# K slabs multiplied beside the first batch's scores, V slabs beside the second's, convolution and prompt heads four quarters later

**Profile.** One profiled execution on the slowest core, in us unless ns is written; L12 is line 12 of the kernel. 1 busy time (PEld: TensorE's weight loads), 2 busy tenths in 40 slices (PEclk: granted clock), 3 DMA queues, 4 the chain that ended last, 5 costly groups with the idle time before them and its releaser, 6 DMA issues.

```text
span 2709.5 us, 49989 instructions
## 1 busy us (share of the span) xinstructions
PE 2611.9 (96%) x20082; PEld 2542.3 (94%) x20082; DVE 1497.4 (55%) x2082; ACT 942.0 (35%) x1075; POOL 354.3 (13%) x630
## 2 busy tenths in 40 slices
PE   7999999999999999988887899999999999999997
PEld 7999999999999999977775899999999999999997
DVE  5555555555555644467786345555555555555655
ACT  5222322223222332354555433222222222222433
POOL 2000000000000120066865010000000000000323
PEclk9999999999999999999999999999999999999998
DMA  5444444444444455799999844444444444444342
GB/s 231 156 143 152 155 141 153 146 149 154 145 149 152 142 185 200 284 377 365 377 375 382 305 155 144 152 150 145 155 147 147 154 142 153 151 143 155 140 145 81
DMA packets 92112, 506.37 MB, mean 187 GB/s; under 512 B 10401, under 2 KB 10402, under 8 KB 51298
## 3 DMA queue, kind: packets, MB, share of 16 engines
q1 hardware_dynamic: 90866, 496.59, 50.5%
q0 software_dynamic: 1136, 8.32, 0.9%
HBM read 495.63 MB, written 9.23 MB: 186 GB/s over the span
## 4 chain that ended last, share of the span: by engine, by line
PE 89%; DMA 3%; ACT 2%; SPq 2%; issue 2%; POOL 1%; DVE 1%; POOLq 0%; DVEq 0%; ACTq 0%
PE bank L1589 26%; PE bank L1590 26%; PE bank L1591 26%; PE bank L1675 2%; PE bank L1677 2%; PE bank L1676 2%; DMA raw<-k_pool 2%; PE bank L1715 1%; PE bank L1764 1%; SPq L427 1%; POOL ssq L518 1%; SPq L422 1%; PE bank L1741 1%; ACT x_hi L666 1%; DMA raw<-v_pool 1%
## 5 line engine op out<-in xcount | busy, mean ns | idle before, releaser
L1589 PE MATMUL bank<-x_hi,w_hi 128*128 128x320 f32 x3584 | 1111.6, 310 | 17.0 <-DVE w_lo L1046 10.9
L1590 PE MATMUL bank<-x_lo,w_hi 128*128 128x320 f32 x3584 | 1109.9, 310 | 0.0
L1591 PE MATMUL bank<-x_hi,w_lo 128*128 128x320 f32 x3584 | 1109.7, 310 | 0.0
L1037 DVE TENSOR_TENSOR w_lo<-raw,w_hi 128x2048 fp32r<-128x2048 f32 x309 | 707.7, 2290 | 305.8 <-ACT w_hi L648 291.0
L648 ACT CAST w_hi<-raw 128x2048 fp32r<-128x2048 f32 x294 | 559.6, 1903 | 838.2 <-PE bank L1591 838.2
L1589 PEld LDWEIGHTS bank<-x_hi,w_hi 128*128 128x128 f32 x3584 | 674.9, 188 | 19.0 <-issue 13.6
L1590 PEld LDWEIGHTS bank<-x_lo,w_hi 128*128 128x128 f32 x3584 | 675.1, 188 | 0.2
L1591 PEld LDWEIGHTS bank<-x_hi,w_lo 128*128 128x128 f32 x3584 | 674.9, 188 | 0.0
L1589 PE MATMUL bank<-mid_hi,w_hi 128*128 128x320 f32 x1408 | 435.3, 309 | 1.0 <-DVE w_lo L1037 1.0
L1591 PE MATMUL bank<-mid_hi,w_lo 128*128 128x320 f32 x1408 | 435.1, 309 | 0.0
L1590 PE MATMUL bank<-mid_lo,w_hi 128*128 128x320 f32 x1408 | 435.1, 309 | 0.0
(11 more groups left out here) (215 smaller groups left out, 2011.7 us busy)
## 6 DMA issues: line engine op xcount, KB each, us to landing
raw<-slabs_ffn SPq DMA_DIRECT2D x264, 1024.0 KB, 4.7
raw<-k_pool SPq DMA_DIRECT2D x128, 512.0 KB, 6.5
raw<-v_pool SPq DMA_DIRECT2D x128, 512.0 KB, 6.4
raw<-slabs_in SPq DMA_DIRECT2D x48, 512.0 KB, 7.8
raw<-slabs_ple SPq DMA_DIRECT2D x18, 1024.0 KB, 4.8
raw<-slabs_in SPq DMA_DIRECT2D x16, 1024.0 KB, 4.8
raw<-slabs_out SPq DMA_DIRECT2D x16, 1024.0 KB, 4.8
h<-x_t SPq DMA_DIRECT2D x4, 640.0 KB, 8.1
```

The costliest lines, as they stand in the source:

```text
L1037: vt.tensor_tensor(w_lo[n % 2][:, :, :], raw[n % 4][:, :].rearrange("p (k n) -> p k n", n=P), w_hi[n % 2][:, :, :].bitcast(F32), ALU.subtr ...
L1589: mm(out, w_hi[w2][:, t, :], xh, start=start, stop=False)
L1590: mm(out, w_hi[w2][:, t, :], xl, start=False, stop=False)
L1591: return mm(out, w_lo[w2][:, t, :], xh, start=False, stop=stop)
```

**Starting point.**

| what | value |
|---|---|
| time, median of 3 | 2712.81 us (2712.27 to 2714.64) |
| the profiled execution's own time | 2711.31 us |
| its span | 2709.5 us |
| PE busy | 2611.9 us, 96% |
| DVE / ACT / POOL busy | 1497.4 / 942.0 / 354.3 us |
| all transfers | 506.37 MB, mean 187 GB/s |

**Reference program.**

```python
def layer_forward(h, p_l, conv_prev, attend, layer_idx, W):
    h = h + 0.5 * swiglu(rms_norm(h, W['g_ffn1']), W['w_ffn1_gate'], W['w_ffn1_up'], W['w_ffn1_down'])
    u = rms_norm(h, W['g_mix']) @ W['w_in']
    q = u[..., :QK_COLS].reshape(b, s, N_HEADS_ATTN, 2, HEAD_DIM_QK)
    k = u[..., QK_COLS:2 * QK_COLS].reshape(b, s, N_HEADS_ATTN, 2, HEAD_DIM_QK)
    v = u[..., 2 * QK_COLS:2 * QK_COLS + ATTN_WIDTH].reshape(b, s, N_HEADS_ATTN, HEAD_DIM_V)
    c_in = u[..., 2 * QK_COLS + ATTN_WIDTH:]
...
    o_attn = attend(q, k, v, lam)          # softmax of map 1 minus lam times softmax of map 2, ALiBi bias
    o_attn = (rms_norm(o_attn, W['g_subln']) * (1.0 - lam_init)).reshape(b, s, ATTN_WIDTH)
    o_conv, conv_new = conformer_conv(c_in, conv_prev, W['w_dw'], ...)   # GLU, causal conv of 31 taps, group norm, swish
    h = h + jnp.concatenate([o_attn, o_conv.astype(o_attn.dtype)], axis=-1) @ W['w_out']
    h = h + 0.5 * swiglu(rms_norm(h, W['g_ffn2']), W['w_ffn2_gate'], W['w_ffn2_up'], W['w_ffn2_down'])
    gate = jax.nn.sigmoid(rms_norm(h, W['g_ple']) @ W['w_ple_gate'])
    h = h + (p_l @ W['w_ple_proj']) * gate
```

**Modification.** The dense stage keeps the 8 Q slabs. The 8 K slabs are multiplied in pass 0 beside the first batch's scores, the 8 V slabs in pass 1 beside the second batch's scores and the first batch's weighing; the convolution and the prompt heads start in pass 2 instead of pass 1 and end in the last pass. The conversion of the last convolution tile for the output projection (`conv_c`) becomes a step of its own, and the first output slab is read last in the ring's order. `slab_half` and `slab_whole` multiply half a slab or a whole one; `read_k` and `read_v` on VectorE scale the product.

```diff
@@ -60,7 +60,7 @@
 FFN_SLABS = 12
 N_FFN = CHUNKS * FFN_SLABS
 N_IN = 40
-N_PRE = 16
+N_PRE = 8
 N_WIN = N_IN - N_PRE
 RING = 5
 WBUF = 3
@@ -90,10 +90,10 @@
 
 def slabs_at(it, q):
 
-    if it == 0:
-        return (2 * q, 2 * q + 1)
-    c, r = divmod(4 * (it - 1) + q, PERIOD)
-    return (8 + 2 * c + r,) if c < 8 and r < 2 else ()
+    if it < 2:
+        return (8 * it + 2 * q, 8 * it + 2 * q + 1)
+    c, r = divmod(4 * (it - 2) + q, PERIOD)
+    return (16 + 2 * c + r,) if c < 8 and r < 2 else ()
 
 
 def ring_order():
...
@@ -104,20 +104,18 @@
         for q in range(GROUPS):
             if it < NB:
                 order += [("K", KV_SLOTS * it + 2 * q + e) for e in range(2)]
-            if it == 0:
+            if it < 2:
                 order += [("S", next(slabs)) for _ in range(2)]
             elif it < NB and slabs_at(*divmod(GROUPS * it + q + 1, GROUPS)):
                 order.append(("S", next(slabs)))
             if it:
-                if it == NB and q == GROUPS - 1:
-                    order.append(("O", 0))
                 order += [("V", KV_SLOTS * (it - 1) + 2 * q + e) for e in range(2)]
-    return order
+    return order + [("O", 0)]
 
 
 ORDER = ring_order()
 RING_AT = {what: n for n, what in enumerate(ORDER)}
-OUT_SLOT = (0, 3, 1, 2)
+OUT_SLOT = (0, 1, 2, 3)
 assert RING_AT["O", 0] % RING == OUT_SLOT[0]
 TURN_AT = {0: 0, 1: 2, "new": 4, 2: 6, 3: 8}
 
...
         def ring_full(what):
             n = RING_AT[what]
             return n % RING, 16 * (n // RING + 1)
 
         def position(it, q):
-            return divmod(4 * (it - 1) + q, PERIOD)
+            return divmod(4 * (it - 2) + q, PERIOD)
...
@@ -607,10 +605,11 @@
                     nc.gpsimd.tensor_tensor(ys, ys, tap_s[k % 2][:, :, :], ALU.add).then_inc(s_tapped, 1)
 
             queries(2)
+            queries(3)
             for c in range(8):
                 sample_taps(c)
-                if c in (0, 1, 2, 4, 5):
-                    queries({0: 3, 1: 4, 2: 5, 4: 6, 5: 7}[c], c + 1)
+                if c in (0, 1, 2, 4):
+                    queries({0: 4, 1: 5, 2: 6, 4: 7}[c], c + 1)
 
             pool.wait_ge(ln_done, 8)
             pool.wait_ge(v_used, KV_SLOTS * NB)
...
@@ -726,11 +725,8 @@
                     squares(1, 3)
                 if j == 2:
                     root(1)
-            with act.Fori(1, 3) as i:
-                for j in range(4):
-                    split_next(S_IN, i, j)
             for j in range(3):
-                split_next(S_IN, 3, j)
+                split_next(S_IN, 1, j)
 
             def exp_tables():
                 nc.scalar.preload_act_table_set("natural_log_exp_and_others")
...
@@ -862,14 +858,15 @@
                 act.wait_ge(s_log, part + 1)
                 nc.scalar.activation(flat, flat, ACT.Exp, scale=-0.5).then_inc(s_r, 1)
 
-            def conv_upper(c0, name):
+            def conv_upper(c0, c1, name):
                 act.wait_ge(half_mm, 2 * N_WIN)
-                act.wait_ge(ln_done, c0 + 4)
-                nc.scalar.copy(x_hi[:, HEADS + c0:HEADS + c0 + 4, 0:SEQ], u_p[:, c0:c0 + 4, 0:SEQ])
-                nc.scalar.copy(x_hi[:, HEADS + c0:HEADS + c0 + 4, SEQ:NTOK].rearrange("p k (s t) -> p k s t", t=TS),
-                               u_s[:, c0:c0 + 4, :, 0:TS]).then_inc(xo_hi, 1)
+                act.wait_ge(ln_done, c1)
+                nc.scalar.copy(x_hi[:, HEADS + c0:HEADS + c1, 0:SEQ], u_p[:, c0:c1, 0:SEQ])
+                nc.scalar.copy(x_hi[:, HEADS + c0:HEADS + c1, SEQ:NTOK].rearrange("p k (s t) -> p k s t", t=TS),
+                               u_s[:, c0:c1, :, 0:TS]).then_inc(xo_hi, 1)
 
             def heads_upper(h0, name):
+                act.wait_ge(half_mm, 2 * N_WIN)
                 act.wait_ge(sub_done, h0 + 4)
                 nc.scalar.copy(x_hi[:, h0:h0 + 4, 0:SEQ], oT[:, h0:h0 + 4, 0:SEQ]).then_inc(xo_hi, 1)
 
...
@@ -891,31 +888,41 @@
             slab_up(0)
             for q in range(GROUPS):
                 slab_up(2 * q + 1)
+                slab_up(2 * q + 2)
+            exp_scores(0, (0,))
+            for q in range(GROUPS):
+                if q == 2:
+                    copy_ET(0, "new")
+                slab_up(9 + 2 * q)
+                copy_ET(0, q)
+                exp_scores(0, ((1, 4), (2,), (3,), ())[q])
                 if q:
                     v_copy(2 * q - 1)
-                slab_up(2 * q + 2)
+                slab_up(10 + 2 * q)
                 v_copy(2 * q)
             v_copy(7)
-            exp_scores(0, (0,))
-            for it in range(1, NB + 1):
+            exp_scores(1, (0,))
+            for it in range(2, NB + 1):
                 b = it - 1
                 for q in range(GROUPS):
                     c, r = position(it, q)
                     groups = ((1, 4), (2,), (3,), ())[q]
-                    if q == 0 and b:
+                    if q == 0:
                         out_read(b - 1)
                     if q == 2:
                         copy_ET(b, "new")
                     if r == 0 and 0 <= c - 1 < 8:
                         head_root(c - 1)
...
                         if r == 0 and c < 8:
-                            half_up(2 * (9 + 2 * c) + 1)
+                            half_up(2 * (17 + 2 * c) + 1)
                     if r == 0 and c < 8:
                         head_exps(c)
                     if r == 1:
                         if c < 8:
                             head_copy(c)
-                        if c - 2 < 8:
-                            sigmoid_tables()
+                        sigmoid_tables()
                         if c < 8:
                             glu_sigmoid(c)
                         if 0 <= c - 2 < 8:
                             conv_sigmoid(c - 2)
-                        if c - 2 < 8:
-                            exp_tables()
+                        exp_tables()
+                    if c == 9:
+                        conv_sigmoid(7)
+                        exp_tables()
                     if r == 2 and 0 <= c - 1 < 8:
                         conv_root(c - 1)
-                    if (it, q) == (NB - 1, 0):
-                        conv_upper(0, "conv_a")
-                    if (it, q) == (NB - 1, 1):
-                        heads_upper(0, "heads_a")
-                    if (it, q) == (NB - 1, 2):
-                        heads_upper(4, "heads_b")
                     if q == GROUPS - 1 and it < NB:
                         exp_scores(it, (0,))
+                    if (it, q) == (NB, 0):
+                        conv_upper(0, 4, "conv_a")
                     if (it, q) == (NB, 1):
+                        heads_upper(0, "heads_a")
+                        heads_upper(4, "heads_b")
                         sample_square(0)
...
                     if (it, q) == (NB, 2):
-                        conv_upper(4, "conv_b")
+                        conv_upper(4, 7, "conv_b")
                         sample_root(0, G_BANK)
                     if (it, q) == (NB, 3):
                         sample_upper(0, "sample_a")
                         slab_upper(0)
+                        conv_upper(7, 8, "conv_c")
             out_read(NB - 1)
             sample_square(1)
             sample_root(1, H_BANK)
...
 
+            def read_k(j):
+                dve.wait_ge(half_mm, 2 * j + 2)
+                vt.tensor_tensor(kT[:, j, :], (G_BANK if j % 2 else D_BANK)[:, 0:NTOK], rinv[:, :], ALU.mult
+                                 ).then_inc(d_read, 1)
+
             def read_v(j):
-                dve.wait_ge(half_mm, 2 * j + 2)
+                dve.wait_ge(half_mm, 2 * (8 + j) + 2)
                 if j >= 2:
                     dve.wait_ge(v_turned, j - 1)
-                vt.tensor_tensor(tmp[j % 2][:, :], (O_BANK if j % 2 else D_BANK)[:, 0:NTOK], rinv[:, :], ALU.mult
+                vt.tensor_tensor(tmp[j % 2][:, :], (G_BANK if j % 2 else D_BANK)[:, 0:NTOK], rinv[:, :], ALU.mult
...
-                    if (it, q) == (NB - 1, 1):
+                    if (it, q) == (NB, 0):
+                        conv_lower(0, 4, "conv_a")
+                    if (it, q) == (NB, 1):
                         heads_lower(0, "heads_a")
-                    if (it, q) == (NB - 1, 2):
                         heads_lower(4, "heads_b")
                     if (it, q) == (NB, 2):
-                        conv_lower(4, "conv_b")
+                        conv_lower(4, 7, "conv_b")
                         sample_scale(0)
                     if (it, q) == (NB, 3):
+                        conv_swish(7)
                         sample_lower(0, "sample_a")
                         slab_lower(0)
+                        conv_lower(7, 8, "conv_c")
             out_store(NB - 1)
             sample_scale(1)
             sample_lower(1, "sample_b")
...
@@ -1648,14 +1666,13 @@
                 if j == 1:
                     pe.wait_ge(evacuated, E(S_IN - 1))
                     sum_features(1)
-            with pe.Fori(1, 4) as i:
-                for j in range(4):
```

(110 more changed lines are left out.)

5 lines of the change are left out of this document (2 added, 3 removed).

**Effect.** New time over old: 1.0025, so close to no change.

The changed kernel takes 2719.68 us (median of 20 runs, 2715.64 to 2724.77); the kernel before took 2714.18 us in the same comparison. The ratio is 1.0025, with a 95% interval of 1.0018 to 1.0031: slower by 5 to 8 us. Runs of either kernel spread over 8 to 9 us.

What follows compares the result with a forecast made beforehand. TensorE sets the pace while slabs are plentiful, then page transfers. Channels 31 us later put the last u_s at 1470, taps' end at 1501; 20 us more start the projection at 1521, 6 us later: 2719 us, range 2706 to 2731.

Steps and rivals of the forecast that it cites:

- the page transfers end before it does: Last pass, behind the last channel's taps: page transfers ran behind those taps before; now nothing does.
- the pass of pages that is saved: Window of pages: one transfer-bound pass of 16 slots less, some 45 us of it.
- The shift of the convolution's start: After the K and V passes: the conv channels start about 31 us later than before.
- Pass 0, with the K slabs: Window's first pass, from 1010 to 1076: 64 us of slabs and scores, about 2 us more until the queries come.
- the wait for the first queries' copies: In the K pass: about 2 us more until the queries, now made at the last moment, are there.
- Pass 1, with the V slabs: 1076 to 1166: the earlier pass's 68.6 us, first batch's work 15.7, new keys 1.5, waits 4.
- the 4 us of waits: In the V pass: 4 us of waits, by the study's own estimate.
- The pace of the tiles: Conv channels in the window: the pace stays, one channel every 39.8 us.
- The last taps: Last channel on GpSimd: its u_s comes at 1470, its taps end at 1501.
- the serial work behind them: Between last taps and output projection: mean through swish, first output slab's cast and split in series, about 20 us by estimate.
- The projection's delay: Start of the output projection: 1521 instead of 1514.66, 6 us later.

**Why the prediction was right.**

It forecast 2719 us, slower by 0.2%; 2719.68 was measured, at a ratio of 1.0025 (1.0018 to 1.0031).

**The main cause.** The change moves the convolution's end into the last pass, where the page transfers end before it does and no longer cover it, as the prediction said. The last tile's 31 taps of the samples on GpSimd (1473.8 to 1505.2 us in the trace, one engine, one op after the other) hold up TensorE for 13.2 us, and the last 10.2 of them are for GpSimd alone; from 1498.7 to 1505.0 us no other engine works. With only those taps left out (all but the first, for one tile of eight) the kernel took 2711.39 us, ratio 0.9992 (0.9983 to 1.0002) to the kernel before: the whole slowdown was gone. Most taps of that tile on both engines (all but the first of the samples' and the first 8 of the prompt's) left out of the kernel before, where page transfers at 410 GB/s ran on for 40 us behind them, gave 2712.32 us, ratio 0.9995 (0.9986 to 1.0005). The same work costs 8 to 9 us in one place and nothing measurable (at most 4 us) in the other.

**The gain was there, and was given back.** One pass of pages now runs under the V slabs: pass 1 took about 80 us (1080 to 1160), in which TensorE was busy for 79.51 of 79.9 us and the DMA engines had a busy share of 0.87. The price was a window that delivers the last tile's input 32.5 us later; the return was 19.7 us of the 75.5 us behind it. The prediction put the pass of pages that is saved at some 45 us; no run shows that figure, and it is no term of its sum. With most of the last tile's ending taken away (the same taps and its normalization) the kernel took 2705.02 us, 7 us less than the kernel before in the same comparison (0.9972, 0.9963 to 0.998). So the exposed end of that tile costs some 14 us (1.0025 - 0.9972 of 2714). That the moved pass is worth the 7 us holds only if the kernel before would gain nothing by the same cut. Its transfers were busy to the end of the window (share 1.02 at 400 GB/s from 1439 to 1515 us), which speaks for it, but of the cut only the taps were tried there.

**Step by step.** The shift of the convolution's start was forecast as 31 us and measured as 30.1 us. In it were three errors that cancel. Pass 0, with the K slabs, was put at 66 us and took 70.3 (1009.9 to 1080.15): the wait for the first queries' copies on GpSimd, now made at the last moment, was 2.5 us where 2 had been allowed, and the rest is mainly a first quarter longer than the others (17.8 us against 16.1) and the scores of the new keys, which the sum left out there. Pass 1, with the V slabs, was put at 90 us and took 80 (to 1160.1), since the 4 us of waits did not come (TensorE was busy 79.51 of 79.9 us) and its work there had been put 6 us too high. From there to the first tile's input it took 30.4 us, where the kernel before took 25.8 (1134.65 to 1160.4); 2.1 us of that are waits for K pages, which the sum did not have. The pace of the tiles was to stay at 39.8 us; it was 40.2 us, 2.4 us more over the seven. The last taps were to end at 1501 and ended at 1505.2, since the tile's input came 1.7 us later than forecast and the taps took some 2 us longer; the serial work behind them was put at 20 us and took 22.3 (1505.2 to 1527.53). The projection's delay came out as 12.9 us in the trace instead of 6, but the two profiled executions lie 4.5 us above and 2.9 us below their medians; the medians moved by 5.5 us. So what the prediction had right is the mechanism, a tail that nothing covers any more, and the size of the loss to a few us. That its total came within 1 us is luck: single steps were off by 2 to 10 us in both directions, the 20 us for the serial work was an estimate without a measurement behind it, and the two traces by which the steps are judged carry 7 us of difference between executions.

**What the prediction did not see.** It treated the end as one chain behind the taps. With most taps of the last tile left out on both engines the time was 2710.69 us, the same as with GpSimd's alone: under the taps lies a second chain, some 8 us shorter. It runs through ScalarE and TensorE in turn. ScalarE, in its program order, was busy 32.6 of the 46.3 us between the last tile's input and the projection, with the last softmax, the heads' casts (in the kernel before made a pass earlier) and five table loads. Taking the last tile's normalization out as well brought 5.3 us more between those two points; since that took work from TensorE and VectorE too, how much of it is ScalarE's is not shown.

On the table loads, the Trainium skill ("ScalarE: Activation LUTs", What ACT_TABLE_LOAD costs) gives 1283 ns for the load and 2.66 us for a whole switch of sets. The traces agree with the first, a mean of 1283 ns over twenty loads in 360 us of the kernel before. They show no more than the load: in the chain of the run without the last tile's taps and normalization a load begins at 1489.71, takes 1.28 us, and the sigmoid starts at 1491.00.

**The clock is not the main cause.** TensorE's granted clock was 0.50 in the idle 10 us, the lower of its two levels (1.2 of 2.4 GHz), and 0.66 to 0.68 in the 20 us after it. The Trainium skill ("TensorE: Matmul & The Clock Gate", Part 1) says that an idle TensorE falls to half rate, and the trace agrees. With GpSimd's taps of the last tile left out the clock was still 0.66 and 0.71 from 1495 to 1515 us, and the slowdown was gone all the same. With 56 matmuls of constants in the waits the clock was 0.83 in the idle stretch and behind it, and the time 2719.55 us, ratio 1.0023 (1.0014 to 1.0033). That run alone would not settle it, since its last 8 added matmuls stood in the path themselves, where they may have cost some 2 us. The lower clock costs something: behind the wait the last tile's mean took 1.40 us, and that of the tile before it 0.74 us at a clock of 1.00 (at 1472.34 us). What full speed there would save was not measured.

**Left open.** How much a transfer-bound end of this window would save in all was not measured; in the run without the last tile's taps and normalization TensorE still waited 5.1 and 4.0 us for ScalarE in the last pass, and for no page.

**What to carry to other kernels.**

When a schedule is moved to hide one thing under another, look at what the moved work was itself hiding under: here a serial tail on GpSimd had been free while 40 us of page transfers came after it, and cost 8 us without them. Measure from the last input of such a tail to the next stage (75.5 us before, 55.8 after), not the shares of busy time; and when the longest chain of a tail is cut, expect the next one just below it, as here, where leaving out VectorE's taps as well brought nothing more.

**What the hardware showed that was not expected.**

The samples' taps were slower in the exposed end: the last tile's 30 multiplications and 30 additions behind the first tap took 29.0 us on GpSimd, against 26.8 us in the kernel before. These 2.2 us lie on the chain. They are not spread evenly over the taps. In the changed kernel three instructions stand out, each while VectorE subtracts a cast of 128x1024 elements (start us, us, what; GpSimd's first, then VectorE's):

```profile
1485.89 1.49 POOL L601 TENSOR_SCALAR tap_s<-u_s,wdw 128x64 f32<-128x64 f32 x1
1495.47 1.33 POOL L605 TENSOR_TENSOR y_c<-y_c,tap_s 128x64 f32<-128x64 f32 x1
1496.79 1.41 POOL L601 TENSOR_SCALAR tap_s<-u_s,wdw 128x64 f32<-128x64 f32 x1
```

```profile
1485.89 1.25 DVE L1380 TENSOR_TENSOR x_lo<-u_p,x_hi 128x1024 fp32r<-128x1024 f32 x1 [0.24 <-ACT x_hi L865]
1495.40 2.48 DVE L1389 TENSOR_TENSOR x_lo<-qT,x_hi 128x1024 fp32r<-128x1024 f32 x2 [0.33 <-ACT x_hi L871]
```

Otherwise an addition took 0.32 to 0.33 us throughout, and a multiplication mostly 0.60 to 0.62 us up to 1495 us, beside VectorE's taps, but 0.44 to 0.45 us from 1498.6 us on, with VectorE idle. The kernel before has one such long instruction in these taps (1.67 us at 1455.71), beside the one subtraction of this size (VectorE, 1455.94, 1.21 us); the heads' two were made elsewhere. So the change put two more of VectorE's subtractions beside the last taps, and they cost GpSimd some 2 us. The Trainium skill ("GPSIMD Engine Reference", 1. Specifications) says that GpSimd shares its SBUF interfaces with VectorE and is held up by VectorE's instructions with two SBUF inputs. The traces agree; no run took VectorE's work away beside these taps alone.

The transfers moved 354 to 383 GB/s per 40 us in the changed kernel from 1220 to 1460 us (DMA share 0.95 to 1.00), but 407 to 415 GB/s at the end of the window in the kernel before (share 1.02 to 1.03), behind the last taps. Why they were faster there was not tried.
